# Key unit 0 ahead of the merge-gate units, and the forget-gate chain and the second query units in new places

### What is the reference?

```python
xn = rms_norm(x, p['norm_mix_pre'])
z = xn @ p['w_in']
fq, fk, fv, ff, lx, lg, gq, gk, gv, glr, gog, mg = jnp.split(z, _split_points(), axis=-1)
...
logf = jax.nn.log_sigmoid((ff + p['b_fox_f']).astype(f32))
c = jnp.cumsum(logf, axis=1)
o = fox_prompt(q, k, v, c)      # softmax(q k / sqrt(128) + c_t - c_s) v, 8 heads x 128
...
mix = jnp.sum(gates * proj, axis=2) @ p['w_out']     # gates = sigmoid(mg), three per channel
```

### What was edited?

Unit `k` 0 is loaded first and multiplied first, each of its 8 row tiles waiting for that tile of the history; the forget-gate projection follows. The 4 units of `mg` 0,0 come after the squares of the history, `k` 1 after those, then `mg` 0,1 and `q` 0. The 4 units of `q` 1, earlier ahead of the values, now stand between the scores of head 0 and the turning of its probabilities, 2 on each side of head 1's scores. VectorE's forget-gate operations (`logs_of_gates`, `sums_of_gates`), which stood among the splits behind `k` 0 and `k` 1, come after the splits of the units up to the second of `v`. The first query turn goes into the values, the second behind head 1's probabilities; the loads, splits and buffer lists follow the new order.

```diff
 for h_ in (0, 1):
     GLA_FILL[h_] = [GLA_FILL[h_][2 * i][0:1] + GLA_FILL[h_][2 * i + 1][0:1] for i in (0, 1)] + [
         BR0[h_][2 * i:2 * i + 2] for i in (0, 1)]
-EARLY = quad("mg", 0, 1) + quad("q", 0) + quad("q", 1)
-UNITS = quad("mg", 0, 0)
+UNITS = []
 for p_ in range(FOX_H // 2):
-    UNITS += [("k", 2 * p_), ("k", 2 * p_ + 1), *(EARLY if p_ == 0 else [])]
-    UNITS += [*quad("v", p_, n=2), *FOX_FILL[4 * p_:4 * p_ + 4]]
+    if p_ == 0:
+        UNITS += [("k", 0), *quad("mg", 0, 0), ("k", 1), *quad("mg", 0, 1), *quad("q", 0), *quad("v", 0, n=2), *quad("q", 1)]
+    else:
+        UNITS += [("k", 2 * p_), ("k", 2 * p_ + 1), *quad("v", p_, n=2)]
+    UNITS += FOX_FILL[4 * p_:4 * p_ + 4]
     UNITS += [("lx", 2 * p_), LG_FILL[2 * p_], ("lx", 2 * p_ + 1), LG_FILL[2 * p_ + 1]]
 UNITS += quad("gq")
 for h_ in range(GLA_H):
...
 NZ = 3
...
-Z_USES = [("mg", 0, 0), ("mg", 0, 1), ("q", 0), ("q", 1), ("trq", 0), ("trq", 1)]
+Z_USES = [("mg", 0, 0), ("mg", 0, 1), ("q", 0), ("trq", 0), ("q", 1)]
 for p_ in range(FOX_H // 2):
     Z_USES += [("trlg", 0)] if p_ == 2 else []
     Z_USES += [FOX_FILL[4 * p_][:-1]]
+    Z_USES += [("trq", 1)] if p_ == 0 else []
     Z_USES += [("lg", p_ // 2)] if p_ % 2 == 0 else []
 Z_USES += [("gq",), ("trgq",), ("trlg", 1), ("og", 0), ("br", 0, 0), ("trog", 0), ("og", 1), ("br", 0, 1), ("trog", 1),
            ("br", 1, 0), ("br", 1, 1)]
...
     Z_USES += [("up", j_), ("tru", j_ - 1)]
 Z_USES += [("dn", 0), ("tru", UPQ - 1), ("dn", 1)]
-HOLD = {("lg", 0): ("mg", 1, 1), ("lg", 1): ("mg", 2, 1), ("q", 1): ("trq", 0), ("br", 2, 0): ("br", 2, 1), ("br", 2, 1): ("trmix", 0), ("out", 0): ("out", 1)}
+HOLD = {("lg", 0): ("mg", 1, 1), ("lg", 1): ("mg", 2, 1), ("br", 2, 0): ("br", 2, 1), ("br", 2, 1): ("trmix", 0), ("out", 0): ("out", 1)}
...
+            for i in range(2):
+                sp.dma_start(X[:, 2 * i:2 * i + 2, :], xt_d[:, 2 * i:2 * i + 2, :]).then_inc(xh_in[i], 16)
             unit(0)
-            unit(1)
-            for i in range(4):
+            for i in range(2, 4):
                 sp.dma_start(X[:, 2 * i:2 * i + 2, :], xt_d[:, 2 * i:2 * i + 2, :]).then_inc(xh_in[i], 16)
-                if i == 1:
-                    for dst, src in ((WS, ws_d), (BFOX[64:FROWS, :], bfox_d)):
-                        sp.dma_start(dst, src).then_inc(ws_in, 16)
-            for u in range(2, 5):
+            for dst, src in ((WS, ws_d), (BFOX[64:FROWS, :], bfox_d)):
+                sp.dma_start(dst, src).then_inc(ws_in, 16)
+            for u in range(1, 9):
                 unit(u)
             for dst, src in ((ID[:, :], ident_d), (MASK, mask_d)):
                 sp.dma_start(dst, src).then_inc(fox_in, 16)
-            for u in range(5, NU):
+            for u in range(9, NU):
...
-            def wide(unit, bank):
+            def wide(unit, bank, first=False):
                 u = AT_UNIT[unit]
                 w_ = [w.rearrange("p (k n) -> p k n", n=P) for w in (high(u), low(u))]
                 pe.wait_ge(w_lo, u + 1)
                 passes = [(k, x, w) for k in range(KT) for x, w in ((0, 0), (1, 0), (0, 1))]
                 for i, (k, x, w) in enumerate(passes):
+                    if first and w == 0:
+                        pe.wait_ge((xh_done, xl_done)[x], k + 1)
...
-            for u in quad("mg", 0, 0)[0:2]:
-                own(u, xn)
+            wide(("k", 0), H[0], True)
...
-                if x == 0:
-                    pe.wait_ge(xh_done, k + 1)
-                else:
-                    pe.wait_ge(xl_done, k + 1)
                 mm = pe.matmul(A56[0:FROWS, 0:T], w[:, k, :], XHL[:, k, x, :], start=(i == 0), stop=(i == len(passes) - 1))
             mm.then_inc(ffg_pe, 1)
...
-            for u in quad("mg", 0, 0)[2:4]:
-                own(u, xn)
-            pe.wait_ge(sq_sum, 4)
-            for k in (0, 4):
-                mm = pe.matmul(H[1][:, 0:HIST], ONES[:, :], SQ[:, k, :], start=(k == 0), stop=(k == 4))
-            mm.then_inc(ss_pe, 1)
+            def history_squares():
+                pe.wait_ge(sq_sum, 4)
+                for k in (0, 4):
+                    mm = pe.matmul(zb("q", 0)[:, 0:HIST], ONES[:, :], SQ[:, k, :], start=(k == 0), stop=(k == 4))
+                mm.then_inc(ss_pe, 1)
...
-                if p > 0:
+                if p == 0:
+                    history_squares()
+                    for u in quad("mg", 0, 0):
+                        own(u, xn)
+                else:
                     pe.wait_ge(xp_sb, n - 1)
-                wide(("k", h), H[0])
-                if p == 0:
-                    norm_columns()
-                else:
+                    wide(("k", h), H[0])
                     lru_gates(n - 1)
                     pe.wait_ge(xp_sb, n)
                 wide(("k", h + 1), H[1])
                 if p == 0:
-                    for u in EARLY:
+                    norm_columns()
+                    for u in quad("mg", 0, 1) + quad("q", 0):
                         own(u, xn)
-                        if u == ("q", 1, 1):
-                            pe.wait_ge(fox_in, 32)
-                            pe.wait_ge(qn_sb, 1)
-                            turn(("trq", 0), QN, 4, trq_pe)
...
+                    def turn_queries(c):
+                        if c == 0:
+                            pe.wait_ge(fox_in, 32)
+                        pe.wait_ge(qn_sb, c + 1)
+                        turn(("trq", c), QN, 4, trq_pe)
                     pe.wait_ge(kh_sb, 2)
-                    values("v", p)
-                    pe.wait_ge(qn_sb, 2)
-                    turn(("trq", 1), QN, 4, trq_pe)
+                    values("v", p, lambda: turn_queries(0), 0)
                     pe.wait_ge(score_consts, 3)
                     pe.wait_ge(negc_done, 1)
                     pe.wait_ge(qt_sb, 1)
                     scores(h)
+                    own(("q", 1, 0), xn)
+                    own(("q", 1, 1), xn)
+                    scores(h + 1)
+                    own(("q", 1, 2), xn)
+                    own(("q", 1, 3), xn)
+                    turn_probs(h)
                     own(fill[0], xn)
-                    scores(h + 1)
                     own(fill[1], xn)
-                    turn_probs(h)
-                own(fill[2], xn)
+                if p > 0:
+                    own(fill[2], xn)
                 times_v(h)
                 turn_probs(h + 1)
+                if p == 0:
+                    turn_queries(1)
+                    own(fill[2], xn)
                 own(fill[3], xn)
                 times_v(h + 1)
...
-            hi_first(2)
+            act.wait_ge(col_in, 16)
+            for k in range(KT):
+                act.wait_ge(xh_in[k // 2], 16)
+                act.activation(XHL[:, k, 0, 0:HIST], X[:, k, :], ACT.Copy, scale=col(C_GPRE + k)).then_inc(xh_done, 1)
+                if k == 3:
+                    hi_first(1)
             act.wait_ge(col_in, 16)
             st(act.activation(C4[:, 0, :], col(C_LAM, 8), ACT.Abs))
             st(act.activation(C4[:, 0, :], C4[:, 0, :], ACT.Exp, scale=-1.0))
-            for k in range(KT):
-                act.wait_ge(xh_in[k // 2], 16)
-                act.activation(XHL[:, k, 0, 0:HIST], X[:, k, :], ACT.Copy, scale=col(C_GPRE + k)).then_inc(xh_done, 1)
+            hi_first(2)
             for k in range(KT):
                 act.activation(SQ[:, k, :], X[:, k, :], ACT.Square).then_inc(sq_ready, 1)
-                if k in (1, 4):
-                    hi_first(3 + k // 4)
+                if k == 3:
+                    hi_first(3)
             hi_first(NSP)
+            hi_after(("k", 0))
             act.activation(C4[:, 0, :], C4[:, 0, :], ACT.Ln, bias=1.0).then_inc(c4_ln, 1)
...
+            act.activation(RNORM[:, 0:HIST], zb("q", 0)[:, 0:HIST], ACT.Ln, bias=EPSC[:, :])
             act.wait_ge(sso_pe, 1)
             st(act.activation(RNORM[:, HIST:T], A7[:, 0:OWN], ACT.Ln, bias=EPSC[:, :]))
             act.activation(RNORM[:, :], RNORM[:, :], ACT.Exp, scale=-0.5).then_inc(rstd_done, 1)
-            for u in quad("mg", 0, 0):
-                hi_after(u)
-            act.wait_ge(rown_done, 1)
-            gate_tanh(0, 0)
...
+            hi_after(("mg", 0, 0, 0))
+            hi_after(("mg", 0, 0, 1))
...
-                hi_after(("k", h))
                 if p > 0:
+                    hi_after(("k", h))
                     lru_root(n - 2)
                     gates_out(n - 1)
                     gates_chain(n - 1)
+                else:
+                    hi_after(("mg", 0, 0, 2))
+                    hi_after(("mg", 0, 0, 3))
                 hi_after(("k", h + 1))
                 if p == 0:
-                    for u in EARLY:
+                    hi_after(("mg", 0, 1, 0))
+                    act.wait_ge(rown_done, 1)
+                    gate_tanh(0, 0)
+                    for u in quad("mg", 0, 1)[1:4]:
                         hi_after(u)
-                        if u == ("mg", 0, 1, 3):
```

(76 more changed lines are left out.)

### What does the profiler show before the change?

The page is one execution under the profiler, slowest core; times in us unless marked ns, Lnnn a source line. Parts: engine busy times, 40 slices in busy tenths (PEclk is TensorE's granted clock), DMA queues, the critical chain, the costliest instruction groups (busy, mean ns, idle before and its releaser), DMA issues.

```text
span 545.0 us, 7107 instructions; the slowest of 8 cores (538.6 to 545.0 us)
## 1 busy us (share of the span) xinstructions
PE 511.1 (94%) x2658; PEld 382.5 (70%) x2658; DVE 400.5 (73%) x570; ACT 341.2 (63%) x478; POOL 55.1 (10%) x86
## 2 busy tenths in 40 slices
PE   4896996999999999999989999999999969999995
PEld 3573784878777877797658879798896646666543
DVE  3759826596868677775877975866648989998775
ACT  4886633275628473736599684554737669877663
POOL 1522010012001200100100011000000002321000
PEclk9998897999999999999998999999999989999999
DMA  8998746334643473318762684835339999999991
GB/s 230 331 296 254 212 155 183 115 129 128 179 153 113 130 232 121 96 46 239 220 207 101 197 218 150 242 104 153 116 117 319 276 333 339 325 329 327 330 303 37
DMA packets 31030, 110.21 MB, mean 202 GB/s; under 512 B 3872, under 2 KB 4224, under 8 KB 30740
## 3 DMA queue, kind: packets, MB, share of 16 engines
q1 hardware_dynamic: 27972, 99.65, 58.8%
q0 software_dynamic: 3024, 10.10, 6.8%
HBM read 107.35 MB, written 2.39 MB: 201 GB/s over the span
## 4 chain that ended last, share of the span: by engine, by line
PE 54%; DVE 14%; ACT 10%; DMA 7%; issue 7%; POOL 1%; DVEq 0%; ACTq 0%; POOLq 0%
PE psum L510 22%; PE psum L522 14%; PE psum L532 11%; ACT w_hi L843 5%; DMA w_raw<-in_wu 4%; DMA w_raw_tail<-in_wu 4%; DVE w_lo L1188 3%; DVE small L1281 1%; DVE arena_a L1278 1%; DVE arena_b L1313 1%; PE psum L631 1%; PE psum L601 1%; POOL arena_b L479 1%; PE psum L768 1%; DVE arena_b L1308 1%
## 5 line engine op out<-in xcount | busy, mean ns | idle before, releaser
L1188 DVE TENSOR_TENSOR w_lo<-w_raw,w_hi 128x1024 fp32r<-128x1024 f32 x145 | 179.2, 1263 | 38.5 <-ACT w_hi L843 33.5
L843 ACT CAST w_hi<-w_raw 128x1024 fp32r<-128x1024 f32 x140 | 143.3, 1047 | 86.8 <-PE psum L522 43.4
L522 PE MATMUL psum<-xn_hi_lo,w_hi 128*128 128x512 f32 x320 | 101.1, 397 | 0.0
L532 PE MATMUL psum<-w_hi,xn_hi_lo 128*128 128x256 f32 x512 | 94.2, 286 | 0.0
L532 PEld LDWEIGHTS psum<-w_hi,xn_hi_lo 128*128 128x128 f32 x512 | 80.2, 191 | 1.7 <-DVE arena_a L1197 0.7
L510 PE MATMUL psum<-w_hi,xn_hi_lo 128*80 128x512 f32 x208 | 73.6, 437 | 6.5 <-DVE w_lo L1188 6.4
L532 PE MATMUL psum<-w_lo,xn_hi_lo 128*128 128x256 f32 x256 | 72.4, 283 | 0.0
L522 PEld LDWEIGHTS psum<-xn_hi_lo,w_hi 128*128 128x128 f32 x320 | 59.5, 188 | 16.3 <-issue 3.9
L522 PE MATMUL psum<-xn_hi_lo,w_lo 128*128 128x512 f32 x160 | 62.4, 390 | 0.0
L1188 DVE TENSOR_TENSOR w_lo_tail<-w_raw_tail,w_hi 128x1024 fp32r<-128x1024 f32 x39 | 49.0, 1281 | 5.8 <-ACT w_hi L843 5.4
L510 PE MATMUL psum<-w_hi,mix_x_hi_lo 128*80 128x512 f32 x160 | 51.5, 403 | 1.5 <-DVE w_lo L1188 0.7
(11 more groups left out here) (273 smaller groups left out, 714.2 us busy)
## 6 DMA issues: line engine op xcount, KB each, us to landing
w_raw<-in_wu SPq DMA_DIRECT2D x145, 512.0 KB, 6.7
w_raw_tail<-in_wu SPq DMA_DIRECT2D x39, 512.0 KB, 19.0
arena_a<-in_ck POOLq DMA_DIRECT2D x4, 512.0 KB, 6.2
arena_a<-in_vp POOLq DMA_DIRECT2D x4, 512.0 KB, 8.5
arena_b<-in_xt SPq DMA_DIRECT2D x4, 432.0 KB, 10.3
lru_w<-in_wax POOLq DMA_DIRECT2D x8, 128.0 KB, 2.8
arena_a<-in_s POOLq DMA_DIRECT2D x1, 1024.0 KB, 10.4
out_gs_new<-arena_a POOLq DMA_DIRECT2D x1, 1024.0 KB, 11.8
```

The costliest lines, as they stand in the source:

```text
L522: mm = pe.matmul(bank, w_[w][:, k, :], XHL[:, k, x, :], start=(i == 0), stop=(i == len(passes) - 1))
L532: mm = pe.matmul(H2[:, t * 2 * P:(t + 1) * 2 * P], XHL[:, k, x, t * P:(t + 1) * P], w(u + k // 4)[:, (k % 4) * 256:(k % 4 + 1) * 256], sta ...
L843: act.copy(high(u), raw_of(u)).then_inc(w_hi, 1)
L1188: dve.tensor_tensor(low(u), raw_of(u), high(u).bitcast(F32), ALU.subtract).then_inc(w_lo, 1)
```

### How long did it take before?

| what | us |
|---|---|
| median of 3 runs | 545.36 (545.07 to 545.96) |
| profiled execution, its own time | 546.96 |
| span of its slowest core (core 3) | 545.0 |
| TensorE busy in the span | 511.1 (94%) |
| VectorE busy | 400.5 (73%) |
| ScalarE busy | 341.2 (63%) |

### What happened to the run time?

New time over old: 0.9942, so faster.

The changed kernel takes 542.07 us (median of 20 runs, 539.62 to 546.09) against 545.58 us before (median of 20). The ratio is 0.9942, with a 95% interval of 0.993 to 0.9954, taken over the fast executions, which leaves out one of the kernel before that took 599.35 us: about 3.2 us faster (the two medians differ by 3.5), where 9 were forecast, and outside the range given. The profiled execution took 539.91 us, so it is one of the fastest of the 20; its slowest core (core 2) has a span of 538.1 us.

The account below looks back on a forecast made before the run. The prediction took TensorE to bound the kernel almost throughout, with its losses in the first 97 us. Its terms, 6.6 + 5.5 - 2 - 1, gave about 9 us won: 536 us, range 531.5 to 541.5.

Parts of the forecast that it names:

- the price of the start: At the kernel's start, TensorE waits for history tiles and runs the first key unit mostly at half clock: 1.5 to 2.5 us lost.
- The gate chain's wait: At 52.38 us, a 4.25 us wait for a split behind VectorE's forget-gate chain, plus half clock after it: 6.6 us back.
- the forecast's two gains: In TensorE's first 97 us: 6.6 us from moving the forget-gate chain, 5.5 from query units filling the first softmax's idle time.
- The softmax: At the first softmax, idle time and half clock cost some 7 us; four query units moved there win back 5 to 6.
- New waits: ScalarE and VectorE get the same work into less time: 1 us allowed for new waits on splits.
- The sum: Over the whole kernel: 6.6 + 5.5 - 2 - 1, about 9 us won.
- That time won early carries to the end: Time TensorE wins in the first 97 us should last to the kernel's end, because the units behind it start earlier too.

### Why was the prediction right in its direction and wrong in its size?

**The step that failed is the price of the start.** The forecast put TensorE's first key matmul near 13.6 us and allowed 1.5 to 2.5 us of loss for the start. It cost 7.4: that much later, by the median of the cores, TensorE had key units 0 and 1, the forget-gate projection and the first four merge-gate units done (48.1 us against 40.7). The first matmul did come at 13.11 us, but the second stood until 20.41, and in both profiled executions of the change every core waited 5.6 to 6.9 us there. This is the main cause of the small gain: one line of VectorE's program, which the change left as it was, splits units 0 and 1 before the low parts of the history. Before, unit 1 was the second to be loaded, and this cost little (VectorE waited 0.90 us for it). With the history and the forget-gate weights loaded ahead of unit 1, its rounding began at 16.63 us, so the low parts, ready to be made from 8.4 us on, began at 18.85. Taking that one line out brought 543.69 us to 536.25 on the same chip, and put TensorE level with the kernel before at the same point (40.7 us, median of the cores). So the start cost 7.4 us more than this order need cost. The forecast has no term for a wait on the low parts, and the diff does not show the line that causes it.

A page of the Trainium skill bears on this: "PSUM — Partial Sum Buffer", section "Engine vs sequencer instructions", says that the queues of ScalarE, VectorE and GpSimd are strictly first in, first out. The trace agrees: VectorE stood idle for 4.70 us ahead of the split of unit 1 while the high parts it needed for the next operation were there.

**The gate chain's wait: right that it goes; that it is worth 6.6 us as a term of its own is not borne out.** In the changed kernel the 4.25 us ahead of the own unit and the half clock behind it are gone. But the chain moved by itself gave only 2.2 us, since TensorE then waited 1.1 to 5.5 us at the query turn: there the queries' scaling stands on ScalarE behind roundings whose loads are late (3.48 us of wait for one load on the slowest core). On that core the loads were long under way, 12.2 us from issue to landing, with the DMA engines busy for 0.99 of the time from 45 to 55 us; why some cores got theirs sooner was not shown. With the start of before kept, chain, query turn and second query units together gave 10.5 us (547.21 to 536.72), near the 11.1 of the forecast's two gains less its allowance for waits. So the two gains hold as a sum; the runs do not tell what each is worth, as the turn moved with the query units.

**The softmax: right.** Before, TensorE ran out of work there, idle for 0.75 and 3.60 us and then at half clock. In the changed kernel the four query units stand in that place, the wait ahead of the first head's matmuls by values is gone on every core (three cores of that execution wait 0.7 to 1.3 us ahead of the second head's), and those 8 matmuls take 1.01 us instead of 2.00. The two kernels with the chain moved and the start of before, one without and one with the query turn and units in their new places, took 544.96 and 536.72 us; the 8.2 us between them are more than the 5 to 6 forecast, and hold the query turn's share too.

**New waits: about right behind the start.** The forecast allowed 1 us for new waits on splits. Behind the start the changed kernel waits 0 to 1.8 us at the query turn, depending on the core. The large new wait, for the low parts behind unit 1's split, stands at the start and was in no term.

**The sum without the stray line comes out near the forecast, in part by luck.** With the line gone the kernel took 536.25 us, 11.0 under the 547.21 of before on the same chip, where the terms said 9. But the terms are not those forecast: the chain by itself gave 2.2 us and not 6.6, query turn and units gave more than forecast, and the start, for which 2 us were taken off, costs nothing that can be seen. The key unit in front wins nothing that can be seen either: with the merge-gate units first the time is 536.72 us, with the keys first and the line out 536.25, and the intervals of their ratios to before overlap.

**That time won early carries to the end: right for the median core, less so for the slowest, which sets the time.** At the second head's matmuls by values, with the same work done in both kernels, the median of the eight cores is 4.9 us ahead (94.7 to 89.8 us), and at the end the median core won 5.3 over the executions on one chip; the kernel won 3.5. The slowest core stands further from the median than before, 3.6 us against 2.2. In one execution of the changed kernel the slowest core ran at a clock of 0.54 from 380 to 390 us, which cost it about 4.6 us, while another core with the same idle gap of 0.64 us kept 1.00. The Trainium skill, "TensorE: Matmul & The Clock Gate", section "What's actually happening", says that the number of matmuls at the low clock varies from run to run of one kernel; what the trace shows is a difference between two cores in one execution, 0.54 against 1.00. What decides which core loses its clock was not shown.

### What carries over to other kernels?

When loads are reordered, go through every engine's program for the old order: an operation that waits for a late load holds all that stands behind it, and it may be in a line that the diff does not show. Price a move by what TensorE meets next, not by the wait that goes: the chain's wait, forecast at 6.6 us, gave 2.2 by itself, because another late operation stood right behind. And read the spans of all cores: a gain on the median core is not the gain of the slowest.

### What was not expected of the hardware?

The same gap of 0.64 us of TensorE's idle time left one core at full clock and was followed on another, in the same execution, by some 10 us at half clock (1.05 us for two matmuls that take 0.62 afterwards), a loss of about 5 us. And cores that run the same program got their loads at different times: with the chain alone moved, four of them (the even-numbered) moved 213 to 238 GB/s from 45 to 55 us and the other four 294 to 318, all with DMA engines busy for 0.96 to 1.01 of the time; at the query turn one core waited 1.08 us and another 5.45.
